# Gate one-hot tiles in fp16: the token index moved from the outer dimensions to the innermost

## The diff under test

The one-hot tiles get the shape [128, NK, G] for [128, TG, NK, 2]. Before, two tokens lay side by side at the end and the tokens of a pair were 2 bytes apart, so that one token's 128 keys, which a weight load or a matmul reads, were 4 bytes apart. After, all 16 tokens of the group lie side by side and one token's keys are 32 bytes apart. For VectorE the values of the picks run over 16 neighbouring elements and repeat for each key, where they ran over 2 and repeated for each key. `iota` grows from 256 to 2,048 elements for a partition and is read without a repeat. The number and the size of the operations on each engine stay the same otherwise, and so do the buffers, the semaphores and the arithmetic.

```diff
-        iota = sb("iota", [P, NK, 2], F16)
-        hot = sb("hot", [P, TG, NK, 2], F16)
-        second, high, low = (sb(n, [P, 2, TG, NK, 2], F16) for n in ("second", "high", "low"))
+        iota = sb("iota", [P, NK, G], F16)
+        hot = sb("hot", [P, NK, G], F16)
+        second, high, low = (sb(n, [P, 2, NK, G], F16) for n in ("second", "high", "low"))
...
-                                    pair, t = u // 2, u % 2
-                                    nc.tensor.matmul(o, second[:, j, pair, :, t], high[:, j, pair, :, t],
-                                                     start=True, stop=False)
-                                    last = nc.tensor.matmul(o, second[:, j, pair, :, t], low[:, j, pair, :, t],
+                                    nc.tensor.matmul(o, second[:, j, :, u], high[:, j, :, u], start=True, stop=False)
+                                    last = nc.tensor.matmul(o, second[:, j, :, u], low[:, j, :, u],
...
-            nc.vector.tensor_copy(iota[:], bcast(k.c("iota"), 2, [P, NK, 2]))
+            nc.vector.tensor_copy(iota[:], bcast(k.c("iota"), 2, [P, NK, G]))
...
-                            kind = [bcast(now[:, m].rearrange("p (g o) -> p g o", o=2), 2, [P, TG, NK, 2])
-                                    for m in range(4)]
-                            every = bcast(iota[:], 1, [P, TG, NK, 2])
-                            nc.vector.tensor_tensor(hot[:], every, kind[0], ALU.is_equal)
+                            kind = [bcast(now[:, m], 1, [P, NK, G]) for m in range(4)]
+                            nc.vector.tensor_tensor(hot[:], iota[:], kind[0], ALU.is_equal)
                             dve.wait_ge(used[j], 2 * n + 2)
-                            nc.vector.tensor_tensor(second[:, j], every, kind[1], ALU.is_equal)
+                            nc.vector.tensor_tensor(second[:, j], iota[:], kind[1], ALU.is_equal)
```

## What the kernel has to compute

```python
i1 = jnp.take_along_axis(si[:, :, 0], ci // PEER_TOPK, axis=-1)
i2 = jnp.take_along_axis(si[:, :, 1], ci % PEER_TOPK, axis=-1)
eid = (i1 * N_KEYS + i2).reshape(t, PEER_HEADS * PEER_TOPK)
gate = jax.nn.softmax(cv, axis=-1).reshape(t, PEER_HEADS * PEER_TOPK)
u = jnp.take(u_tab, eid, axis=0)
act = jax.nn.gelu(jnp.einsum('td,ted->te', xb, u).astype(jnp.float32), approximate=False) * gate
vv = jnp.take(v_tab, eid, axis=0)
return jnp.einsum('te,ted->td', act.astype(xb.dtype), vv)
```

## The kernel as it stood

| | |
|---|---|
| median of 3 runs | 6203.82 us (6203.1 to 6216.72) |
| the profiled execution | 6216.72 us |
| its span | 6214.9 us |
| PE, PEld busy | 4794.0 us (77%), 4242.2 us (68%) |
| DVE busy | 4382.4 us (71%) |
| ACT busy | 1685.2 us (27%) |
| POOL busy | 869.6 us (14%) |
| HBM | 170 GB/s over the span |

### One profiled run, no edit

The page is one execution under the profiler, slowest core; times in us unless marked ns, Lnnn a source line. Parts: engine busy times, 40 slices in busy tenths (PEclk is TensorE's granted clock), DMA queues, the critical chain, the costliest instruction groups (busy, mean ns, idle before and its releaser), DMA issues. The chain is left out here.

```text
span 6214.9 us, 78762 instructions
## 1 busy us (share of the span) xinstructions
PE 4794.0 (77%) x27154; PEld 4242.2 (68%) x27154; DVE 4382.4 (71%) x7959; ACT 1685.2 (27%) x2272; POOL 869.6 (14%) x548
## 2 busy tenths in 40 slices
PE   7677767664349999999587778777854359999998
PEld 1366756664348998898576667677754349999896
DVE  0255555449868999999455565655359869999998
ACT  0022222211153333333211112122111253333333
POOL 0000000001003333333000000000011003333332
PEclk9788888887679999999788889888977679999999
DMA  7211101101049999998000000000100069999996
GB/s 266 100 41 35 36 13 38 48 27 33 8 200 382 399 402 392 401 397 343 30 25 24 18 16 21 24 20 25 56 31 30 27 256 404 398 402 394 386 401 265
DMA packets 287008, 1058.65 MB, mean 170 GB/s; under 512 B 24176, under 2 KB 130928, under 8 KB 214256
## 3 DMA queue, kind: packets, MB, share of 16 engines
q0 software_dynamic: 73728, 536.90, 21.4%
q1 hardware_dynamic: 176240, 385.02, 17.2%
q10 hardware_dynamic: 36864, 134.23, 5.6%
HBM read 998.92 MB, written 57.15 MB: 170 GB/s over the span
## 5 line engine op out<-in xcount | busy, mean ns | idle before, releaser
L1884 POOL DMA_INDIRECT dense_ring<-in_peer_uv,rows x512 | 774.6, 1513 | 1865.5 <-DVE dense_total L2014 1230.4
L1898 PE MATMUL psum<-peer_in_hi,dense_u_hi 128*128 128x384 f32 x2048 | 691.4, 338 | 68.1 <-DVE dense_u_lo L1996 68.0
L1898 PE MATMUL psum<-peer_in_hi,dense_u_lo 128*128 128x384 f32 x2048 | 690.6, 337 | 0.0
L1898 PE MATMUL psum<-peer_in_lo,dense_u_hi 128*128 128x384 f32 x2048 | 689.3, 337 | 0.0
L2014 DVE SCALAR_TENSOR_TENSOR dense_total<-dense_ring,dense_scaled,dense_total 128x1024 f32<-128x1024 f32 x508 | 629.2, 1280 | 0.1
L2001 DVE SCALAR_TENSOR_TENSOR dense_ring<-dense_ring,tokens 128x1024 f32<-128x1024 f32 x512 | 624.2, 1219 | 0.0
L1909 PE MATMUL psum<-dense_v_hi,dense_a_hi 128*128 128x512 f32 x1536 | 599.0, 390 | 10.8 <-DVE dense_a_lo L2030 10.6
L1909 PE MATMUL psum<-dense_v_hi,dense_a_lo 128*128 128x512 f32 x1536 | 602.6, 392 | 0.0
L1909 PE MATMUL psum<-dense_v_lo,dense_a_hi 128*128 128x512 f32 x1536 | 601.9, 392 | 0.0
L1610 POOL TENSOR_TENSOR top_w_lo<-top_w,top_w_hi 128x1024 fp32r<-128x1024 f32 x32 | 94.8, 2981 | 3413.3 <-ACTq L1577 3413.2
L1898 PEld LDWEIGHTS psum<-peer_in_hi,dense_u_hi 128*128 128x128 f32 x2048 | 387.4, 189 | 80.4 <-DVE dense_u_lo L1996 70.8
(11 more groups left out here) (348 smaller groups left out, 10088.3 us busy)
## 6 DMA issues: line engine op xcount, KB each, us to landing
dense_u<-in_peer_u SPq DMA_DIRECT2D x256, 512.0 KB, 8.8
dense_v<-in_peer_uv ACTq DMA_DIRECT2D x256, 512.0 KB, 9.1
mod_w<-in_w_mod SPq DMA_DIRECT2D x24, 2048.0 KB, 7.8
gate_matrix<-gate_stage SPq DMA_DIRECT2D x12, 4096.0 KB, 11.2
dense_g<-gate_matrix SPq DMA_DIRECT2D x128, 384.0 KB, 12.5
gdn_w<-in_gdn_w_in SPq DMA_DIRECT2D x48, 512.0 KB, 3.3
ssd_w<-in_ssd_w_in SPq DMA_DIRECT2D x40, 512.0 KB, 3.3
top_w<-in_peer_w_q SPq DMA_DIRECT2D x32, 512.0 KB, 3.8
```

Source lines behind the costliest of these rows:

```text
L1884: nc.gpsimd.indirect_dma_start(out=ring[:, s % RING], out_offset=None, in_=uv_dram, in_offset=bass.IndirectOffsetOnAxis(ap=rows[:, s // NG ...
L1898: last = nc.tensor.matmul(out, w[:, b, cut], parts[x][:, kt], start=(kt == 0 and m == 0), stop=(kt == KT - 1 and m == 2))
```

## Measured

The kernel now needs 1.8% more time.

The changed kernel took 6329.72 us (median; 6317.64 to 6335.92) and the kernel before 6210.27 us (6203.1 to 6223.29), four runs each. The ratio over all runs taken side by side is 1.0183, 95% interval 1.0167 to 1.0200: slower by 1.8%.

The account below looks back on a forecast made before the run. VectorE was taken to bound the gate phase, with slack on TensorE; 6204 us plus 3 us for the longer cast and 7 us for dearer reads gave 6214 us, range 6193 to 6282 us.

Parts of the forecast that it names:

- Who bounds the phase before: Gate phase: VectorE bounds it at 10.8 us per pair of groups; TensorE's 64 matmuls take 6.8 or 3.7 us.
- VectorE is unchanged: Gate phase: VectorE's four operations in fp16, at the same size, stay at 1.2 us each as before.
- The longer cast: VectorE's key-number cast, 2,048 elements for 256: some 2.1 us, about 1.6 us delaying each layer's phase, 3 us in two.
- The price of the wide reads: TensorE's reads 32 bytes apart: hidden in slack if free or below half more at low clock; dearer shows partly, 7 us.
- the term of 7 us: Allowance for dearer TensorE reads showing in stretches at 1.2 GHz and behind the last group: 7 us.
- The prediction's other side: TensorE's far-apart reads cost double, 13.7 us a pair at 1.2 GHz, becoming the bound: 70 us, 6274 us; no separate chance.
- The clock as a rescue: Higher TensorE load might bring 2.4 GHz, at which doubled reads' 7.3 us a pair stay hidden; no separate chance.

## Afterwards

### Why the prediction was wrong

The prediction said 6214 us, within 0.3% of before; the changed kernel took 6329.72 us, 1.8% more than before by the ratio over all runs.

**The main cause.** TensorE's matmuls in the gate phases went from 107 ns each (at 1.2 GHz; 57 ns at 2.4 GHz) to 240 ns, because their moving operands (`high` and `low`) are now read with 32 bytes from one element to the next, where it was 4 bytes. The moving operand is the one that the MATMUL itself reads; the other, `second`, is loaded as weights ahead of it. With the new tiles kept and only TensorE's addresses put back (the products then mix tokens, at the same number and size of operations), the kernel took 6210.6 us, 1.0004 times the kernel before (0.9993 to 1.0016); with the new layout on the moving operands alone it took 6319.45 us. VectorE stood idle at the end of the first phase and the matmuls still came at 240 ns, so the two engines don't slow each other here. A pair of groups (32 tokens) is 64 matmuls, at 240 ns 15.4 us, and VectorE, which had bounded the phase with 10.8 us for a pair, waits for tiles to come free. That is 4.6 us for each of 24 pairs, 110 us of the 111.4 us by which the two spans differ.

**Who bounds the phase before: right.** VectorE's 10.8 us for a pair of groups and TensorE's 6.8 us at most were read rightly from the trace. With four tokens side by side, a step of 8 bytes, a matmul took 117 ns, slower than both levels of before, and the kernel 6210.11 us beside 6209.58 us: 7.5 us for a pair stay hidden.

**VectorE is unchanged: right.** Its operations took 1.22 to 1.23 us in both layouts, and with the new layout written by VectorE and read by TensorE at the old addresses the kernel kept the old time.

**The longer cast: the step was right, the size wrong.** It was put at 2.1 us, for 0.29 us of the short one, and at 3 us of delay for two layers. It took 1.23 us for 2,048 elements where the short one took 0.29 us for 256, and the phase's first one-hot operation came 5.56 us after the start of the cast where it came 4.99 us after it: 0.6 us in each layer. The error was to scale a short operation's time to eight times its size without a row for the long one (eight times 0.29 us would be 2.3 us, and the step from there to 2.1 and to 1.6 us of delay isn't worked out either).

**The price of the wide reads: this is the step that failed.** The prediction let a read that costs nothing, or less than half more at the low clock, vanish in the slack, and put 7 us in its sum for a dearer one; no row of the profile gave a price. The slack it relied on was 10.8 / 64 = 169 ns a matmul. The measured price was 240 ns, 2.25 times the 107 ns, and the term of 7 us was in truth 110 us. The prediction's other side had the mechanism right, TensorE becoming the bound, and the size too small: a doubling, 2.9 us a pair, 70 us (6204 + 70 = 6274 us, without the 3 us of its own cast), where 4.6 us a pair were measured. That doubling was borrowed from a strided write of ScalarE, which no run ties to TensorE's read, so that it came near is luck. It also called the old read one of every fourth byte; it is a 2-byte element in every 4 bytes. With no row for the price, half of the chance still went to a read cheap enough to hide, and that rested on the width of the slack alone.

**The clock as a rescue: wrong.** The prediction's way out was that the higher load brings 2.4 GHz and halves the price. In fact the granted clock was 0.50 for the whole phase while TensorE showed as busy for 179 of 180 us; before it had been 0.73, at a busy share of 55%. A busy share near 100% in the profile did not raise the clock while each matmul took 240 ns; that TensorE waited for its data in that time is an inference. Nor would the clock have helped: with eight more matmuls on neighbouring elements ahead of each token's two, the granted clock was 1.00 through the phase and the wide-stepped matmuls still took 220 to 230 ns, next to filling ones at 59 ns.

**Which read it is.** With the 32-byte step only on `second`, the tile loaded as weights, the kernel took 6208.41 us and the pitch was 107 ns at 1.2 GHz and 66 ns at 2.4 GHz. So the loads hid behind the matmuls with 32 bytes of step, wholly at 1.2 GHz and but for some 9 ns at 2.4 GHz. With the step on the moving operands alone the pitch was 234 ns. By the step of the moving read, at 128 columns, a matmul took 57 ns (2.4 GHz) or 107 ns (1.2 GHz) with 4 bytes, 117 ns at a granted clock of 0.50 and of 0.86 alike with 8 bytes, 234 ns with 16 bytes (seen at 1.2 GHz only), and 234 to 240 ns with 32. From 8 to 16 bytes the time doubles and from 16 to 32 it stays, which fits a price of about 1.8 ns for each aligned stretch of 16 bytes that the read touches (64 stretches 117 ns, 128 stretches 234 ns; the 32 stretches of the old read would be 59 ns by it, which the 57 ns at 2.4 GHz bear out and the 107 ns at 1.2 GHz cover). The count by stretches is an inference from these four steps, as no run moved the alignment.

The Trainium skill, "SBUF — State Buffer", the note on SBUF cachelines, says that lines are 16 bytes, that two accesses to a line are needed for full bandwidth, and that each access to a new line pays. This case's runs agree on where the full price begins: 234 ns with a step of 16 bytes, and no more than 240 ns with 32. On two accesses to a line they agree at 1.2 GHz nearly (117 for 107 ns) and not at 2.4 GHz, where the 8-byte step still took 117 ns for 57; there the measurement decides.

### What to carry to other kernels

Look at the moving operand's step in bytes before anything else when a layout changes: for fp16 a token index of 8 or 16 innermost made each matmul of 128 columns take 234 to 240 ns (with 16 still 220 to 230 ns at the full clock), while the step of 16 on the stationary operand left the kernel's time as it was. An interleave of 2 or 4 costs VectorE no more than one of 16 (1.22 to 1.23 us for 2,048 elements in each), and TensorE's matmuls took 107 or 57 ns by the clock with 2 and 117 ns with 4, which the slack hid here. And slack is to be held against a measured price: 10.8 us for 6.8 us of TensorE's work looked wide, and was not wide enough for 2.25 times as much.

### What the runs showed that was not expected

- A matmul whose moving read is slow counts as busy and still leaves the granted clock at 0.50: 179.18 us busy of 180 us at 1.2 GHz, where dense filling in the same place gave 1.00.
- The time of such a matmul is fixed in nanoseconds to within a few per cent (240 ns at 1.2 GHz, 220 to 230 ns at 2.4 GHz), so a faster clock buys little there.
- With the wide step on `second` alone its weight loads took 161 ns each in the median, where they took 145 ns before, and cost the pitch nothing at 1.2 GHz. In the changed kernel they took 148 ns.
- VectorE's cast of 2,048 fp32 elements with a repeated operand to fp16 took 1.23 us, 0.6 ns for each element of a partition; 256, 512 and 1,024 elements took 0.29, 0.43 and 0.69 us in the kernels with 2, 4 and 8 tokens side by side.
